# Four low parts of a weight projection go from VectorE to GpSimd, and two high parts of another are made in later pairs

## The edit

Units 13 to 16 of the recurrence get their low part from GpSimd, called behind the clearing of `aT` and ahead of the powers for the heads' norms; the four `lo` calls on VectorE go, and VectorE's `lo(U_H + 17)` waits for `w_lo` first. In the first attention the high parts of units `U_AO + 2` and `U_AO + 3`, made by ScalarE after pairs 0 and 1, are made after pairs 2 and 4. The work is the same in all.

```diff
@@ gpsimd
             pool.memset(aT[:, 0:2, :, :], 0.0).then_inc(S("hconst"), 1)
+            for u in range(U_H + 13, U_H + 17):
+                lo_unit(u)
             for b in range(4):
                 power(C_HEADS + b)
@@ scalar, first attention
             def probs_made(p):
                 if p in OUT_AFTER[:3]:
                     out_hi("", OUT_AFTER.index(p))
-                if p < 2:
-                    hi(U_AO + 2 + p)
+                if p in (2, 4):
+                    hi(U_AO + 1 + p // 2)
@@ vector, recurrence
             take(MASKED)
-            lo(U_H + 13)
             decayed(0)
             take(0)
-            lo(U_H + 14)
             decayed(1)
             take(1)
-            lo(U_H + 15)
             decayed(2)
             take(2)
-            lo(U_H + 16)
             decayed(3)
...
+            vec.wait_ge(S("w_lo"), U_H + 17)
             lo(U_H + 17)
```

## The computation

```
h = LN(a*h + sparse_attention(h));  h = LN(a*h + swiglu(h))      # layer 0: 16 heads, top 64 keys of an indexer
h = LN(a*h + gated_recurrence(h));  h = LN(a*h + swiglu(h))      # layer 1: 8 heads of 128
h = h + attention(rms(h));  h = h + conv_ffn(rms(h));  rms(h)    # the second network

def step(S, inp):                    # the recurrence, by chunks of the sequence
    b = cumsum(g);  decay = exp(b_t - b_s) where s <= t
    attn = einsum('bhtsk,bhsk->bhts', decay * q, k)
    o = attn @ v + (q * exp(b)) @ S
```

## Baseline

| | |
|---|---|
| median of 3 runs | 949.01 us (948.93 to 949.58) |
| the profiled run, its own time | 951.03 us |
| its span | 949.0 us |
| TensorE busy | 923.1 us, 97% |
| VectorE busy | 590.3 us, 62% |
| ScalarE busy | 457.8 us, 48% |
| GpSimd busy | 156.0 us, 16% |
| low parts on VectorE | 124, 288.9 us |
| low parts on GpSimd | 18, 83.0 us |

### One profiled run, no edit

How to read it: one execution, slowest core, us unless ns; L and a number is a source line. 1 busy time by engine, 2 the same in 40 slices (tenths; PEclk the granted TensorE clock), 3 DMA queues, 4 the chain that set the end, 5 groups by cost and what they waited for, 6 DMA issues and landing times.

```text
span 949.0 us, 13816 instructions
## 1 busy us (share of the span) xinstructions
PE 923.1 (97%) x5667; PEld 760.8 (80%) x5667; DVE 590.3 (62%) x957; ACT 457.8 (48%) x609; POOL 156.0 (16%) x128
## 2 busy tenths in 40 slices
PE   8989999999999999899999999999999999999996
PEld 6867788888887997688888888878777788888885
DVE  5874774554648579978736456494223567777775
ACT  5775352433433443543425343345656465564653
POOL 3283300000005500013000000040355201010011
PEclk9999999999999999999999999999999999999999
DMA  8981466555646644245755555449432465555531
GB/s 292 208 163 46 148 228 198 179 179 192 204 143 217 221 147 166 92 131 178 245 178 179 192 199 185 164 158 320 133 134 89 155 207 185 185 178 178 180 130 45
DMA packets 104382, 164.98 MB, mean 174 GB/s; under 512 B 4011, under 2 KB 74714, under 8 KB 104320
## 3 DMA queue, kind: packets, MB, share of 16 engines
q1 hardware_dynamic: 101056, 152.61, 48.6%
q0 software_dynamic: 3264, 11.49, 5.6%
HBM read 159.89 MB, written 4.19 MB: 173 GB/s over the span
## 4 chain that ended last, share of the span: by engine, by line
PE 84%; DVE 8%; ACT 4%; DMA 1%; issue 1%; POOL 1%; SPq 0%; DVEq 0%; POOLq 0%; ACTq 0%
PE PG L1791 12%; PE PA L1791 12%; PE PG L1793 12%; PE PG L1792 12%; PE PA L1793 12%; PE PA L1792 11%; DVE wlo L600 1%; DVE work L1516 1%; ACT whi L591 1%; PE PG L1927 1%; PE TB L2379 1%; PE TB L2042 1%; PE TB L1947 1%; PE PA L2196 1%; PE PA L2195 1%
## 5 line engine op out<-in xcount | busy, mean ns | idle before, releaser
L600 DVE TENSOR_TENSOR wlo<-raw,whi 128x2048 fp32r<-128x2048 f32 (+1 forms) x124 | 288.9, 2346 | 65.5 <-ACT whi L591 65.4
L591 ACT ACTIVATE whi<-raw 128x2048 fp32r<-128x2048 f32 (+1 forms) x142 | 268.7, 1908 | 49.9 <-PE PA L1793 18.7
L1791 PE MATMUL PG<-whi,xlo 128*128 128x512 f32 x548 | 218.4, 399 | 0.3 <-DVE xlo L1098 0.2
L1793 PE MATMUL PG<-whi,xhi 128*128 128x512 f32 x548 | 214.1, 391 | 0.0
L1792 PE MATMUL PG<-wlo,xhi 128*128 128x512 f32 x548 | 213.9, 390 | 0.0
L1793 PEld LDWEIGHTS PG<-whi,xhi 128*128 128x128 f32 x548 | 103.1, 188 | 22.0
L1791 PEld LDWEIGHTS PG<-whi,xlo 128*128 128x128 f32 x548 | 103.2, 188 | 21.8 <-DVE wlo L1322 0.8
L1792 PEld LDWEIGHTS PG<-wlo,xhi 128*128 128x128 f32 x548 | 103.3, 189 | 20.1
L1791 PE MATMUL PA<-whi,xlo 128*128 128x512 f32 (+1 forms) x292 | 117.1, 401 | 1.8 <-DVE xlo L1098 1.3
L1793 PE MATMUL PA<-whi,xhi 128*128 128x512 f32 (+1 forms) x292 | 112.5, 385 | 0.0
L1792 PE MATMUL PA<-wlo,xhi 128*128 128x512 f32 (+1 forms) x292 | 112.2, 384 | 0.0
(11 more groups left out here) (289 smaller groups left out, 1175.3 us busy)
## 6 DMA issues: line engine op xcount, KB each, us to landing
raw<-in_ffn_w_gate SPq DMA_DIRECT2D x44, 512.0 KB, 4.0
raw<-in_ffn_w_up SPq DMA_DIRECT2D x44, 512.0 KB, 5.0
raw<-in_ffn_w_down SPq DMA_DIRECT2D x22, 1024.0 KB, 4.8
raw<-in_w_up SPq DMA_DIRECT2D x44, 512.0 KB, 4.6
raw<-in_hgrn_w_in SPq DMA_DIRECT2D x16, 1024.0 KB, 5.3
raw<-in_w_qkv SPq DMA_DIRECT2D x12, 1024.0 KB, 5.3
raw<-in_w_down SPq DMA_DIRECT2D x11, 1024.0 KB, 4.8
raw<-in_att_w_o SPq DMA_DIRECT2D x4, 1024.0 KB, 5.8
```

Of the source, the lines that this page charges most:

```text
L591: nc.scalar.activation(whi[:, g, 0:n_], raw[:, s, 0:n_], ACT.Copy).then_inc(S("w_hi"), 1)
L600: nc.vector.tensor_tensor(wlo[:, s, 0:n_], raw[:, s, 0:n_], whi[:, g, 0:n_].bitcast(F32), ALU.subtract).then_inc(S("w_lo"), 1)
L1791: mm(dst, xl[:, k, rows], whi[:, g, cols], start=first, stop=False)
L1793: return mm(dst, xh[:, k, rows], whi[:, g, cols], start=False, stop=last_)
```

## Measured

Run time stayed within half a per cent, up by 0.48%.

The changed kernel takes 954.11 us (median of 5 runs, 953.89 to 955.4). The kernel before, with two more runs beside it, takes 949.58 (5 runs, 948.93 to 950.64). The ratio is 1.0048, with a 95% interval of 1.0036 to 1.0061. The forecast was 952.6 in a range of 947.3 to 956.0, with 0.68 on slower.

What follows compares the result with a forecast made beforehand. The prediction took VectorE's unbroken chain in the recurrence (356.7 to 401.4 us) as the bound, with TensorE 97% busy overall. 12.45 us added less 8.62 removed gave +3.8, attention -0.2, so +3.6: 952.6 us, range 947.3 to 956.0.

Steps and rivals of the forecast that it cites:

- The wait for level 0's half: Recurrence: VectorE's first decay must wait for TensorE's first half of level 0, formerly hidden by a low part; 1.0 us.
- The rest of low part 13: Recurrence, level 0: the first decay multiply is held until GpSimd's low part for unit 13 lets go at 365.4; 0.35 us.
- Low part 14: Recurrence, level 0: GpSimd's low part goes ahead of the second decay multiply and holds it until 370.5; 4.5 us lost.
- Low part 15: Recurrence, level 1: GpSimd's low part runs from 372.9 to 377.5 and holds the decays; 2.75 us lost.
- The wait at level 3: Recurrence: VectorE's decays of level 3 wait for TensorE's half level; 0.75 us.
- Low part 16: Recurrence, level 3: GpSimd's low part holds until 390.55 and delays the decays; 3.1 us lost.
- The walk: Step-by-step timing of the recurrence's levels 0 to 3: 12.45 us added, 8.62 removed, 3.8 us later.
- 0.6 left at the end of pair 3: First attention: of 0.8 to 1.1 us gained by moving high parts, some 0.6 remain after pair 3.
- TensorE gets it 0.4 late: First attention, pair 5: the high part moved behind pair 4 delays the turned copy, reaching TensorE 0.4 us late.
- GpSimd held back through a decay step: Rival, recurrence: VectorE keeps the port through whole decay steps, GpSimd enters only in copies and pauses; 947.9 us, chance 0.18.
- Nothing held: Rival, recurrence: GpSimd's low parts hold no VectorE instruction and TensorE sets the pace; 944.8 to 946 us, chance 0.07.
- Masked copies held too: Rival, recurrence: GpSimd's low parts hold VectorE's masked copies as well as the decays; 958.1 us, chance 0.09.

Runs made afterwards that it cites:

- the version that only writes: Kernel before, with GpSimd clearing the low-part places of units 13 to 16 for as long as a low part takes; result incomplete; 946.53 us.
- halves, no new wait: The changed kernel with all four GpSimd low parts each issued as two subtractions of 1024 columns, one behind the other; 953.83 us.
- GpSimd reads one input: The changed kernel with each GpSimd low part replaced by two copies of the high part, so the result differs from the reference; 951.65 us.
- unit 13 alone: Kernel before, with only unit 13's low part moved to GpSimd, 14 to 16 still on VectorE, attention as before; 948.69 us.
- beside the copies, unit 16 in pauses: Unit 13 and gated halves of 14 and 15 on GpSimd; unit 16 in halves in VectorE's waits before level 3's decays and the cross block's copies; 947.95 us.
- beside the copies: Kernel before, with unit 13 on GpSimd, 14 and 15 there in halves waiting for the decays, 16 on VectorE behind the cross block's copies; 947.54 us.

## Looking back

### Why the prediction was right

**The mechanism.** The step that decided, that a waiting GpSimd instruction comes ahead of the next VectorE instruction, rested on 0.43 us in the earlier trace rows (0.99 against 0.56). That is thin evidence, from one instruction of one element, and the rows of before had no low part beside decay multiplies. It came out as forecast: one multiply of 5.08 us at 364.49, "about 5 us near 366", and low parts 13 and 14 together 9.63 on GpSimd, 4.6 and 5.0. TensorE's wait near 370 came too, 3.0 forecast and 3.02 measured, with the stretch at the low clock behind it.

**The terms.** The wait for level 0's half: 1.0 predicted, 1.07 measured. The rest of low part 13: 0.35 and 0.31. Low part 14: 4.5 and 4.39. Low part 15: 2.75 and 2.99. The wait at level 3: 0.75 and 1.22. Low part 16: 3.1 and 3.15. Removed: 8.62.

**The step that was mis-sized.** The walk gave +3.83, 0.7 us less than the 4.51 measured, and 0.47 of that is the wait at level 3. It let level 2 end 0.3 us behind level 1's copies (382.5 against 382.2). In the trace level 2 is fed bank by bank by these copies, takes 2.17 us where level 0 took 1.38 in the kernel before, and ends 0.6 behind them (381.38 against 380.79); in the kernel before it did the same (378.49 against 377.90), so the rows had it. The 18 products and level 3 start later by as much, while VectorE, with low part 15 on GpSimd and nothing left to make, is through its copies at 385.22 and waits until 386.44. The rest of the 0.47 is three roundings of under 0.1. The other 0.24 is low part 15.

**The attention.** From the first transposes' start to the closing ones' it is 37.57 us against 37.45 before, and alone it measures 0.9993 (0.9984 to 1.0002). The wait of 1.03 at 69.81 is gone and 0.42 and 0.34 stand in its place:

```profile
72.09 0.57 PE L1946 MATMUL TB<-work 128*64 128x64 f32 x12 [0.42 <-ACT work L696]
...
83.77 0.57 PE L1946 MATMUL TB<-work 128*64 128x64 f32 x12 [0.34 <-ACT work L696]
```

The forecast of "0.6 left at the end of pair 3" came out as 0.43, and "TensorE gets it 0.4 late" in pair 5 as 0.56 lost, so the net is about zero instead of -0.2.

**The sum.** +3.8 - 0.2 was forecast, +4.51 and about nothing measured. Against the median of the runs beside it, 949.58, the forecast difference of 3.6 gives 953.2; 954.11 came.

**The rivals.** GpSimd held back through a decay step: refuted by the 5.08. Nothing held: refuted for this change. Its price, 944.8 to 946, was near the 946.53 of the version that only writes, but not for the reason given for its smaller gain, a stretch at the low clock: the granted clock of that run was 1.00 from 357 to 397. On the clock of the trace of before, level 4 began there at 386.4, 1.0 us later than the 385.4 of that walk, and 0.71 of this is the pause at level 2. Masked copies held too: refuted by 3.27 against 3.27.

All lengths against all medians, in us from the kernel before:

| version | length | median |
|---|---|---|
| the change | +4.51 | +4.53 |
| recurrence part alone | +4.38 | +4.51 |
| halves, no new wait | +4.36 | +4.32 |
| GpSimd reads one input | +2.37 | +2.14 |
| unit 13 alone | -0.71 | -0.82 |
| beside the copies, unit 16 in pauses | -1.00 | -1.56 |
| GpSimd only writes | -2.85 | -2.92 |
| beside the copies | -3.09 | -1.91 |

The last row is the one that does not agree. There unit 16's low part stands behind the end of the stretch, and two low parts in a row (4.48 us from 400.94) delay the squares' sums. But that costs nothing in the end, since what follows the cross block takes 547.3 us there and 547.5 before (547.2 to 547.7 in all ten traces). What lies ahead of the stretch varies by more: in the traces low part 12 starts between 356.31 and 358.56. Among the latest starts are those of this version and of the kernel before, whose profiled executions both have a clock of 0.51 or 0.52 from 53.5 to 57.0; set against each other, 947.62 against 951.03, they differ by 3.4. This version's twelve runs fall into two groups, five from 946.05 to 946.68 and six from 947.52 to 947.92, with one at 949.6. The median and the profiled run lie in the upper group, while 14 of the 23 runs of before lie in their lower one, up to 949.62. So the medians compare unlike executions here, and -1.91 is likely too small. That this stretch of low clock parts the groups is not shown, since only one run of each version has a trace.

### What to carry to other kernels

Before work is moved to GpSimd, list what VectorE does in the same microseconds and count its SBUF inputs: a subtraction on GpSimd beside copies out of PSUM was free here, and beside two-input multiplies it cost 4.4 us where it had cost VectorE 2.2. If the two must overlap, give the GpSimd instruction a wait that places it beside the harmless instructions (here, with unit 16 back on VectorE, +4.5 us became -1.9); cutting it into pieces without such a wait changes nothing. And price the work removed by who is late next: of 8.62 us taken off VectorE at no cost at all only 2.9 came through, because TensorE's levels came no faster than every 5.6 to 6.5 us and ScalarE's gate work stood in the chain behind them.

### What the runs showed that I had not expected

- A one-input copy on GpSimd (1.90 us alone) holds VectorE's two-input multiplies as a two-input subtraction does, 2.38 us for 0.69; a fill does not, 0.69 beside it.
- The copy pays too: its 1.90 us became 2.42 and 2.23 beside the multiplies, one multiply getting in ahead of each.
- With both queues full the engines take turns one instruction each (2.89 and 2.85 us for two multiplies around two halves), so a short VectorE instruction pays for a long GpSimd one each time.
